# Norms applied late, cumulative sums moved, and the last expert pair handled by column halves

## What was changed

- Second norm: `h` itself is transposed, in two column halves, the first while the output projection's last chunks run. The row scale is applied to the scores, in the exponential's scale and in the maximum. The first half of the first query chunk runs before the second half of the transposes.
- Third norm: `h` itself is transposed, half of it during the attention's projection; the row scale is applied to the logits and in the 0/1 matrices that gather rows. The identity products that start the sums in `wide` move: one ahead of the rank products, three into the first pair. The gate table is finished after the first 0/1 matrices. A gather is handed over in two halves.
- The cumulative sums' products, which stood ahead of the memory norm's transposes, stand behind the recurrence's gate products. The exponentials that they need are one chunk earlier on ScalarE.
- The router's weights and biases, the last gain and the down biases are loaded from SyncE's queue instead of GpSimd's.
- The last pair is taken out of the loop: it gathers nothing, its last down chunk runs all of the left column half first, and copies, combining, squares and stores go by column halves, with one of the last four pieces scaled by ScalarE.

```diff
@@ -436,11 +448,17 @@
                     refill(j + PAIRS, [sp_.value_load(spill_int[0:1, bass.ds(j * 2 + b, 1)], min_val=0,
                                                       max_val=EXPERTS - 1) for b in range(2)])
             out_v = out[0].rearrange("(t p) d -> p t d", p=P)
-            for t in range(T):
-                for half in range(2):
-                    at = slice(half * BANK, (half + 1) * BANK)
-                    sp_.wait_ge(out_made, 2 * t + half + 1)
-                    sp_.dma_start(out_v[:, t, at], xn[:, t, at]).then_inc(stored, 16)
+            def store(t, half):
+                at = slice(half * BANK, (half + 1) * BANK)
+                sp_.dma_start(out_v[:, t, at], xn[:, t, at]).then_inc(stored, 16)
+            for half in range(2):
+                sp_.wait_ge(out_made, half + 1)
+                store(0, half)
+            sp_.wait_ge(out_made, 3)
+            store(1, 1)
+            sp_.wait_ge(scaled, 1)
+            store(1, 0)
             sp_.wait_ge(stored, 16 * 2 * T)
...
@@ -626,7 +639,7 @@
             for c in range(4, 8):
                 if c == 5:
                     norm_scale(1)
-                if c == 7:
+                if c == 6:
                     act.wait_ge(sp_step, 1)
                     act.activation(sp[:, 2, :], sp[:, 1, :], ACT.Exp).then_inc(sp_act, 1)
                     act.activation(expA[:, :], heads_bc[:, 1, :], ACT.Exp).then_inc(sp_act, 1)
@@ -717,11 +730,15 @@
                 at = slice(KH * half, KH * (half + 1))
                 act.wait_ge(ssd_out, half + 1)
                 act.activation(mT_hi[:, at, :], zs[:, at, :], ACT.Copy).then_inc(ssd_hi, 1)
+            make_hi(2 * Q0)
+            norm_squares(2, (0,))
+            norm_turned(2, (0, 1))
             make_hi(2 * Q0 + 2)
-            preload(ACT.Sqrt)
-            norm(2)
-            norm_turned(2)
+            norm_squares(2, (1,))
+            norm_turned(2, (2, 3))
+            make_hi(2 * Q0 + 3)
+            norm_root(2)
...
@@ -776,9 +793,9 @@
             make_hi(2 * DENSE)
             preload(ACT.Sqrt)
-            norm(3)
-            preload(ACT.Exp)
-            for b in (1, 3):
+            for half in range(2):
+                norm_squares(3, (half,))
+                b = 2 * half + 1
                 wait_misc_filled(act, f"norm3_{b}")
...
+                                   accum_out=stats[:, 4, half, t:t + 1]).then_inc(squared["act"], 1)
                 act.wait_ge(mean_made, 4 + t + 1)
-                act.activation(stats[:, 4, 4, t:t + 1], stats[:, 4, 3, t:t + 1], ACT.Sqrt).then_inc(root_made, 1)
+                act.activation(stats[:, 4, 4, t:t + 1], stats[:, 4, 3, t:t + 1], ACT.Sqrt, scale=1.0 / D)\
+                    .then_inc(root_made, 1)
+            act.wait_ge(gained, 1)
+            act.wait_ge(rstd_made, 4 + T)
+            act.activation(xn[:, 1, 0:BANK], xn[:, 1, 0:BANK], ACT.Copy, scale=stats[:, 4, 5, 1:2]).then_inc(scaled, 1)
...
+                    pe.wait_ge(normed["act"], n + 1)
+                    pe.wait_ge(normed["dve"], n + 1)
+                else:
+                    pe.wait_ge(h_added, 4 * (n - 2) + (4 if banks[-1] == 3 else 2))
+                for b in banks:
                     name = f"norm{n}_{b}"
                     wait_misc_free(pe, name)
                     for j in range(2):
@@ -934,12 +965,6 @@
                 pe.wait_ge(convolved, s + 1)
                 in_chunk(1, s)
-            wait_misc_free(pe, "cumsum")
-            pe.wait_ge(dtA_made, 1)
-            bank = misc_bank("cumsum")
-            for t in range(T):
-                pe.matmul(bank[:, t * HEADS:(t + 1) * HEADS], tri, dtA[:, t, :], start=True, stop=True)
-            pe.matmul(bank[:, 2 * HEADS:3 * HEADS], ones, dtA[:, 0, :], start=True, stop=True).then_inc(misc_filled, 1)
             norm_turn(1)
             pe.wait_ge(gates_landed, 64)
@@ -950,6 +975,12 @@
                 for w in range(2):
                     last = pe.matmul(bank[:, w * S:(w + 1) * S], bd[:, w, j, :], xr[:, j, :], start=True, stop=True)
                 last.then_inc(misc_filled, 1)
+            wait_misc_free(pe, "cumsum")
+            pe.wait_ge(dtA_made, 1)
+            bank = misc_bank("cumsum")
+            for t in range(T):
+                pe.matmul(bank[:, t * HEADS:(t + 1) * HEADS], tri, dtA[:, t, :], start=True, stop=True)
+            pe.matmul(bank[:, 2 * HEADS:3 * HEADS], ones, dtA[:, 0, :], start=True, stop=True).then_inc(misc_filled, 1)
             for s in range(WIDE):
                 pe.wait_ge(wide_freed, s + 1)
                 in_chunk(2, s)
@@ -1053,11 +1084,12 @@
             pe.wait_ge(ssd_split, 2)
             for n in range(4):
                 project_rows(OUT0 + 4 + n, ssd_T, n, (n // 2, 2 + n // 2), False, True)
-            norm_turn(2)
-            def q_chunk(c):
-                project_T(Q0 + c, x_T, ("norm2_1", "norm2_3") if c == 0 else None)
+                if n == 2:
+                    norm_turn(2, (0, 1))
+            def q_chunk(c, halves=(0, 1)):
+                project_T(Q0 + c, x_T, ("norm2_1", "norm2_3") if c == 0 else None, halves)
             def score(hd):
                 name = f"score{hd}"
@@ -1091,8 +1123,9 @@
                                          start=(m == 0), stop=(m == 1))
                 last.then_inc(misc_filled, 1)
-            pe.wait_ge(h_added, 2 * T)
-            q_chunk(0)
+            q_chunk(0, (0,))
+            norm_turn(2, (2, 3))
+            q_chunk(0, (1,))
             q_chunk(1)
             score(0)
             q_chunk(2)
@@ -1108,29 +1141,33 @@
             prob_turn(3)
             attend(2)
             attend(3)
-            for n in range(4):
+            def logits(half):
+                pe.wait_ge(misc_freed["dve"], frees("dve", f"norm3_{2 * half}"))
+                pe.wait_ge(misc_freed["act"], frees("act", f"norm3_{2 * half + 1}"))
+                for k in range(KH * half, KH * (half + 1)):
+                    for t in range(T):
+                        last = pe.matmul(misc_bank("logits")[:, t * EXPERTS:(t + 1) * EXPERTS],
+                                         xT[:, k, t * P:(t + 1) * P], wr[:, k, :], start=(k == 0 and t == 0),
+                                         stop=(k == KT - 1), skip_group_check=True)
+                return last
+            for n in range(3):
                 project_rows(O0 + n, o_T, n, (n // 2, 2 + n // 2), True, True, ("o1", "o3") if n < 2 else None)
-            def start_sum(half):
-                pe.wait_ge(h_added, 4 * T - 2 + 2 * half)
-                for t in range(T):
-                    pe.matmul(wide[:, 2 * t + half, :], ident[:, :], h[:, t, half * BANK:(half + 1) * BANK], start=True,
-                              stop=False, skip_group_check=True)
-            start_sum(0)
-            start_sum(1)
-            norm_turn(3)
-            pe.wait_ge(misc_freed["dve"], frees("dve", "norm3_3"))
-            pe.wait_ge(misc_freed["act"], frees("act", "norm3_3"))
+            norm_turn(3, (0, 1))
+            project_rows(O0 + 3, o_T, 3, (1, 3), True, True, halves=(0,))
             pe.wait_ge(router_landed, 32)
             wait_misc_free(pe, "logits")
-            for t in range(T):
-                for k in range(KT):
-                    last = pe.matmul(misc_bank("logits")[:, t * EXPERTS:(t + 1) * EXPERTS], xT[:, k, t * P:(t + 1) * P],
-                                     wr[:, k, :], start=(k == 0), stop=(k == KT - 1))
-            last.then_inc(misc_filled, 1)
+            logits(0)
+            project_rows(O0 + 3, o_T, 3, (1, 3), True, True, halves=(1,))
+            norm_turn(3, (2, 3))
+            logits(1).then_inc(misc_filled, 1)
+            def start_sum(t, half):
+                pe.matmul(wide[:, 2 * t + half, :], ident[:, :], h[:, t, half * BANK:(half + 1) * BANK], start=True,
+                          stop=False, skip_group_check=True)
+            start_sum(0, 0)
             wait_misc_free(pe, "rank")
             pe.wait_ge(sel_made, T)
...
+                        last = pe.matmul(pair_ps[1][:, k * P:(k + 1) * P], every_other(h, t, k),
                                          pick[:, t, :], start=(t == 0), stop=(t == T - 1))
-                last.then_inc(picked, 1)
+                    if k % KH == KH - 1:
+                        last.then_inc(picked, 1)
             def combine(t):
...
+                        pe.wait_ge(xsel_made, p * 2 + (k // KH + 1))
                     pair_landed(pe, p, chunk)
                     for n in range(2):
...
                     pe.wait_ge(y_made["dve"], p)
                 up_bias(p, 0)
-                pe.wait_ge(xsel_made, p + 1)
                 gate_up(p, 0)
+                if first(p):
+                    start_sum(0, 1)
+                    start_sum(1, 0)
+                    start_sum(1, 1)
                 if not first(p) and isinstance(p, int):
...
@@ -1215,7 +1264,8 @@
```

(118 more changed lines are left out.)

## The program it belongs to

```python
def rmsnorm(x, g):
    y = xf * lax.rsqrt(jnp.mean(xf * xf, axis=-1, keepdims=True) + NORM_EPS)
    return y * g
...
    h = h + hybrid_mixer(rmsnorm(h, norm_mix), w_in, ..., w_out)
    h = h + memory_cross_attention(rmsnorm(h, norm_xattn), rmsnorm(mem, norm_mem), w_q, w_kv, w_o)
    h = h + moe_ffn(rmsnorm(h, norm_moe), w_router, b_router, w_gate_up, b_gate_up, w_down, b_down)
    return rmsnorm(h, norm_final)
...
def memory_cross_attention(hn, mn, w_q, w_kv, w_o):
    scores = einsum(q, k) * (X_HEAD_DIM ** -0.5)
    probs = softmax(scores)
    return einsum(probs, v) @ w_o
...
def moe_ffn(hn, ...):
    logits = xt @ w_router + b_router
    top_val, top_idx = lax.top_k(logits, TOP_K)
    gate = softmax(top_val)
    # for every expert, on the rows that chose it:
    g_, u_ = clipped even and odd columns of xb @ w_gate_up[e] + b_gate_up[e]
    act = (u_ + 1.0) * (g_ * sigmoid(SWIGLU_ALPHA * g_))
    y = act @ w_down[e] + b_down[e]          # added to its token with weight gate
```

## Baseline

| What | us |
|---|---|
| Median time of three runs | 1303.67 |
| Time of the profiled execution | 1301.33 |
| Its span | 1299.4 |
| TensorE busy in the span | 1186.3 (91%) |
| TensorE waits for the cumulative sums' input | 66.5 to 73.35 |
| Output projection ends, query products begin | 271.7, 279.85 |
| Attention's projection ends | 342.85 |
| Logits' products | 350.30 to 354.12 |
| First pair's gather | 360.21 to 365.93 |
| First pair's gate and up products start | 367.25 |
| Period of the pairs, second to fourth and fifth on | 54.7, 59.05 |
| Last pair: gather for a pair that isn't there | 1269.52 to 1273.55 |
| Last pair: second activation ready | 1271.60 |
| Last pair: down products | 1274.89 to 1288.84 |
| Last weights landed | about 1282 |
| Combining | 1289.68 to 1293.35 |
| Last row of the result made | 1296.87 |

### One profiled run, no edit

The page is one execution under the profiler, slowest core; times in us unless marked ns, Lnnn a source line. Parts: engine busy times, 40 slices in busy tenths (PEclk is TensorE's granted clock), DMA queues, the critical chain, the costliest instruction groups (busy, mean ns, idle before and its releaser), DMA issues.

```text
span 1299.4 us, 15575 instructions
## 1 busy us (share of the span) xinstructions
PE 1186.3 (91%) x6158; PEld 642.9 (49%) x6158; DVE 349.1 (27%) x696; ACT 254.2 (20%) x392; POOL 232.8 (18%) x117
## 2 busy tenths in 40 slices
PE   6979999989899999999998989899989889898987
PEld 6978997878744434343433424242423334242423
DVE  3548865524322112111211211120211202111202
ACT  4676554455400000000000000000000000000002
POOL 6739956763400000000000000000000000000000
PEclk9989999989989989999999999999999999999999
DMA  7625624445879999999999999999999999999995
GB/s 216 211 94 157 198 103 131 161 162 227 332 306 394 426 412 425 429 426 426 428 423 427 424 429 426 428 422 428 426 425 429 423 429 423 430 426 428 423 426 231
DMA packets 80450, 454.48 MB, mean 350 GB/s; under 512 B 9248, under 2 KB 38112, under 8 KB 47648
## 3 DMA queue, kind: packets, MB, share of 16 engines
q1 hardware_dynamic: 78400, 452.05, 85.6%
q10 hardware_dynamic: 1744, 1.14, 0.3%
q0 software_dynamic: 272, 0.80, 0.2%
HBM read 452.92 MB, written 1.05 MB: 349 GB/s over the span
## 4 chain that ended last, share of the span: by engine, by line
PE 53%; DMA 21%; issue 11%; POOL 10%; DVE 3%; ACT 1%; POOLq 0%; SPq 0%; DVEq 0%
DMA ring<-in_w_gate_up_dram 21%; PE misc L1179 20%; PE misc L1233 17%; POOL w_lo L490 10%; PE misc L1151 5%; PE wide L890 2%; PE wide L868 2%; PE wide L1158 1%; PE wide L897 1%; PE misc L1167 1%; DVE scratch L1654 1%; DVE scratch L1670 1%; ACT scratch L805 1%; PE misc L1196 1%; PE wide L1270 0%
## 5 line engine op out<-in xcount | busy, mean ns | idle before, releaser
L1179 PE MATMUL misc<-ring,scratch 128*64 128x512 f32 x1984 | 445.6, 598 | 36.8 <-DMA ring<-in_w_gate_up_dram 35.9
L1179 PEld LDWEIGHTS misc<-ring,scratch 128*64 128x64 f32 x1984 | 134.6, 137 | 330.6 <-issue 252.1
L490 POOL TENSOR_TENSOR w_lo<-ring,w_hi 128x1024 fp32r<-128x1024 f32 x88 | 224.3, 2570 | 106.6 <-ACT w_hi L580 106.6
L1233 PE MATMUL misc<-ring,scratch 128*64 128x512 f32 x1024 | 223.3, 593 | 13.6 <-ACT scratch L805 13.6
L1653 DVE TENSOR_SCALAR scratch<-misc 128x512 f32<-128x512 f32 x32 | 22.1, 691 | 519.8 <-PE misc L1179 519.8
L1233 PEld LDWEIGHTS misc<-ring,scratch 128*64 128x64 f32 x1024 | 84.5, 137 | 141.3 <-issue 139.6
L580 ACT ACTIVATE w_hi<-ring 128x1024 fp32r<-128x1024 f32 x88 | 92.6, 1057 | 82.0 <-PE wide L868 52.2
L868 PE MATMUL wide<-aT_hi,w_hi 128*128 128x256 f32 x384 | 79.8, 290 | 1.6 <-DVE aT_lo L1328 1.4
L1151 PE MATMUL misc<-scratch,xn 128*128 128x128 f32 x544 | 70.2, 289 | 11.3 <-DVE scratch L1654 9.0
L868 PE MATMUL wide<-aT_lo,w_hi 128*128 128x256 f32 x384 | 78.7, 287 | 0.0
L1151 PEld LDWEIGHTS misc<-scratch,xn 128*128 128x128 f32 x544 | 67.1, 201 | 15.1 <-issue 13.6
(11 more groups left out here) (271 smaller groups left out, 960.9 us busy)
## 6 DMA issues: line engine op xcount, KB each, us to landing
ring<-in_w_gate_up_dram SPq DMA_DIRECT2D x124, 2048.0 KB, 22.6
ring<-in_w_down_dram SPq DMA_DIRECT2D x128, 1024.0 KB, 24.8
ring<-in_w_in_dram SPq DMA_DIRECT2D x20, 1024.0 KB, 5.3
ring<-in_w_kv_dram SPq DMA_DIRECT2D x8, 1024.0 KB, 5.2
ring<-in_w_out_dram SPq DMA_DIRECT2D x8, 1024.0 KB, 5.0
ring<-in_w_q_dram SPq DMA_DIRECT2D x4, 1024.0 KB, 5.0
ring<-in_w_o_dram SPq DMA_DIRECT2D x4, 1024.0 KB, 5.0
xbc<-in_w_gate_up_dram SPq DMA_DIRECT2D x2, 2048.0 KB, 12.2
```

What stands on the lines that cost most here:

```text
L490: pool.tensor_tensor(w_lo[:, n % UNITS, :, :], slot_view(slot)[:, KH * half:KH * (half + 1), :], w_hi[:, n % UNITS, :, :], ALU.subtract).t ...
L1179: last = pe.matmul(ps[SLOTS * half:SLOTS * (half + 1), n * BANK:(n + 1) * BANK], xsel[:, k, SLOTS * b:SLOTS * (b + 1)], weights(p, chunk)[ ...
L1233: last = pe.matmul(pair_ps[0][SLOTS * b:SLOTS * (b + 1), n * BANK:(n + 1) * BANK], actT[:, b, f % 4, SLOTS * (f // 4):SLOTS * (f // 4 + 1) ...
```

## A guess before measuring

TensorE bounds the dense part, the weight stream the expert pairs. 12 us before the pairs, less the sum starts, gives the stream about 9.5; the end adds 3.5: 1303.7 - 13 = 1290.7 us, range 1285.5 to 1297.

## Timing with the edit

The edit saved 0.68% of the run time.

The changed kernel takes 1293.81 us (median of four runs, 1293.28 to 1295.99) against 1303.57 us for the kernel before (four runs, 1301.42 to 1304.03): a ratio of 0.9932, with a 95% interval of 0.9914 to 0.9949. That is 9.8 us less where 13 were forecast. The profiled executions lie 7.6 us apart (spans of 1299.4 and 1291.8 us).

What follows compares the result with a forecast made beforehand.

Steps and rivals of the forecast that it cites:

- 12 us before the pairs: Ahead of the first expert pair: 5.5 us from the cumulative sums, 2.5 from the second norm, 4 from 342.85 to 367.25 us.
- 2.7 lost in the first pair: First pair: three of the four sum starts now sit ahead of slots the weight stream waits for, costing 2.7 us.
- 3.5 at the end: Last pair to the end: 1.8 us from an earlier down product, 0.84 before combining, 0.9 from norm and stores by halves.
- the 9.5 us that the prediction gives for the stream: Weight stream: about 9.5 us gained from the savings before the pairs, against the sum starts in the first pair.
- A microsecond before the pairs restarts the stream a microsecond earlier: Before the first pair: saved time counts only because the stream, standing still in 365 to 370 us, restarts earlier.
- The cumulative sums' move: 5.5 us: Sums moved behind the gates: the 6.8 us wait vanishes; 5.5 counted, as ScalarE's gates may give a little back.
- The second norm: 2.5 us: Before the second norm's transposes: 2.5 us of the 4.1 us wait and the half clock after it.
- The third norm and the routing: 4 us: From 342.85 to 367.25 us: 4 us from the sums' start, work moved ahead, shorter tables and half the gathered rows.
- The strongest rival to the prediction: Dense stages stall on ScalarE's and GpSimd's late weight parts; with the unrolled last pair's code, 1308 us; slower given 0.02.

## Looking back

### Why the prediction was right in its direction and too high in its size

The main cause of the measured 9.8 us is that TensorE reaches the first expert pair earlier, and the largest part of that is the second norm applied late: with it put back the kernel took 1299.13 us instead of 1293.81, 5.3 us more. The head start reaches the end because the pairs are bound by the weight stream, which runs at 99 to 100% of its engines and starts again only when the first pair frees slots. In the profiled executions the first pair starts 9.95 us earlier, of which 1.8 are the faster pace of the very first products, the last wait for weights ends 8.4 us earlier, and the span is 7.6 us shorter. The measured 1293.81 us lie within the forecast range of 1285.5 to 1297, but of the three parts of the sum (12 us before the pairs, 2.7 lost in the first pair, 3.5 at the end) the last had the wrong sign, and within the first an overcount and an undercount partly cancelled. That the total came out near is in part luck. (12 less 2.7 is 9.3 and not the 9.5 us that the prediction gives for the stream, and the whole is then 12.8; it does not matter at this size.) Step by step:

- *A microsecond before the pairs restarts the stream a microsecond earlier.* Right. When two copies on VectorE were put elsewhere, the pairs started 2.8 us earlier and the last wait for weights ended 2.9 us earlier; with the second norm put back it was 5.2 and 5.5 us later. Only the pair from which the stream sets the pace was misread: in the kernel before, the period of 59.05 us is reached from the seventh pair on and not from the fifth; the fourth and fifth take 54.7 us and wait for no weights.
- *The cumulative sums' move: 5.5 us.* This step failed most. The move brought 1.15 us between the two traces, and 1.55 us against a kernel with the sums put back, which took 1296.53 us. The prediction expected the 6.8 us wait to vanish, since the next work needed nothing of it. But the next work waits for the memory norm's splits on VectorE, and with the exponentials a chunk earlier VectorE now reaches two tiny copies while GpSimd subtracts: they took 4.66 us instead of 0.36, and a wait of 5.9 us arose. With the copies moved behind the splits the wait fell to 3.3 us, the kernel took 1289.77 us, and the stretch that the move was to shorten took 12.6 us against 18.1 before the change: these are the 5.5 us.
- *The second norm: 2.5 us.* Too low: the traces show 5.0, and 4.0 against the kernel with the norm put back. Half the query chunk covers part of the second half's additions and transposes, so that 2.2 us of waiting are left of 4.1. And behind the wait of 4.1 us the granted clock was 0.50 (276 to 280 us). Behind the shorter wait it stayed at 1.00 in the changed kernel's profiled execution, but not in those of the kernels with the cumulative sums or the end put back, where it cost 1.5 us.
- *The third norm and the routing: 4 us.* The traces show 2.3. The order of work came out as foreseen, but the clock fell to 0.50 earlier than before, a cost that the prediction did not name: 16 of the logits' matmuls took 3.28 us, the other 16, earlier, 1.86, and the gather 6.33 us against 5.72. In the profiled executions of three variants (with the cumulative sums put back, with the end put back, and with the identity products one pair later) the clock fell later, and the same 16 matmuls took 1.94 to 2.33 us. There the stretch from the attention's projection to the first pair, which holds the same work, took 42.5 to 42.6 us instead of 44.1, and before the change 46.4. So the work moved is worth 3.8 us, nearly the 4, and the earlier fall of the clock takes 1.5 of them in some executions.
- *Three sum starts in the first pair cost the stream 2.7 us.* The standstill in question did grow from 1.55 to 4.4 us, but from the first pair's start to the end of the last wait for weights only 1.55 us were lost against the kernel before. With them one pair later it was still 1.1 us, and the kernel took 1292.83 us.
- *The end: 3.5 us.* Wrong in sign for the traces: from the last wait for weights to the end it was 35.0 us before and 35.8 after, and with the whole end put back the kernel took 1293.96 us, the same. The prediction counted 1.8 us for the gather of 4 us that the last pair no longer does, 0.84 us for a wait before combining, and 0.9 us for norm and stores by halves. The first came almost whole: the down product starts 8.9 us after the last wait for weights instead of 10.5. The halves brought 0.4 us together, from the product's end to the end of the span: the wait before combining only fell to 0.6 us, and the last two pieces are now ready at the same moment, at 1288.7 us, and the stores end 3.05 us later instead of 2.5. What the prediction left out is that the gather had kept the clock up. Without it TensorE waited 2.8 us, the granted clock was 0.50 in 1265 to 1270 us, and the down product took 16.73 us instead of 13.95, which is more than all the savings. With 20 useless products in the wait it took 14.2 us at a clock of 1.00, besides 0.56 us of waiting for weights. It then ended 23.6 us after the last wait for gate and up weights, against 24.5 in the kernel before, so even at full clock the stream left less than 1 us to be won there.

The Trainium skill, page "TensorE: Matmul & The Clock Gate", Part 1, says that the throttled clock of 1.2 GHz is the default state, and that activity releases it to 2.4 GHz. This case agrees with its two levels: the 64 matmuls of the down product needed 13.95 us at a granted clock of 1.00, and 16.73 us where it was 0.50 for the first part of them.

The strongest rival to the prediction, ScalarE and GpSimd late with the parts of the weights, did not come about: TensorE's waits for the low parts are 2.8 us in total in both kernels. The extra code of the unrolled pair cost nothing that the traces show: the same code ran its product in 14.2 us with useless products ahead of it.

What stays open: the medians differ by 9.8 us and the two spans by 7.6, of which 1.8 are the first products' pace. The profiled execution before, at 1301.33 us, is faster than any of the four timed ones, and where those lost their time no trace shows. What the router's and biases' loads from SyncE's queue are worth was not tested on its own. So the parts in the traces are no exact split of the 9.8 us.

### What to carry to other kernels

Work without use on an engine can be what keeps its clock up: before taking such work off TensorE, look at what it waits for then, and at the granted clock in the stretch behind it. When a wait is moved away, read what the next instruction waits for, and which engines will now run side by side that did not before; here a copy of eight elements a partition took back most of a 6.8 us gain. Where a weight stream bounds the long part, time saved ahead of it counted nearly in full here, and time saved behind its last transfers only as far as the last of them allowed.

### What was not expected of the hardware

- Two VectorE copies of 64x8 elements took 4.66 us together when they started beside two GpSimd subtractions of 128x1024 elements (4.65 us), and 0.36 us beside an idle GpSimd.
- The same first products ran slower in some executions than in others (0.63 against 0.40 us for two), while the granted clock of 16 to 18 us is recorded as 1.00 in both. Between the two profiled executions it moved all that followed by 1.8 us.
- A wait of 2.8 us on TensorE in the last pair was followed by the half clock in each of the five profiled executions that had it (down product 15.30 to 16.73 us), a wait of 2.2 us in the query stage in two of the six that had it (10.2 us to the first scores instead of 8.7).
